# A third buffer for stored queries and keys, and earlier splits of the first output weight tiles, in a hybrid attention layer

### Which function is being tuned?

```python
h = rmsnorm(x, norm_attn_g)
proj = h @ w_in                      # dq | dk | dv | sq | sk | sv
dq, dk = partial_rope(dq), partial_rope(dk)
# A: differential attention, 4 heads with two score maps each, causal
p = softmax(where(causal, dq @ dk.T * scale, -inf))
a = p[map 0] - lam * p[map 1];  d_out = rmsnorm(a @ dv) * (1 - lambda_init)
# B: stick-breaking attention, 8 heads, strictly causal
z = sq @ sk.T * scale
s_out = rmsnorm((sigmoid(z) * prod_{s<j<t}(1 - sigmoid(z_tj))) @ sv)
x = x + concat(d_out, s_out) @ w_out
h2 = rmsnorm(x, norm_ffn_g)
x = x + (silu(h2 @ w_gate) * (h2 @ w_up)) @ w_down
return rmsnorm(x, final_norm_g)
```

### What does the change do?

- The finished queries and keys have three places in turn instead of two. The third lies where the two masks are put later.
- The output weight tiles 0, 1 and 2 are split at steps 20, 34 and 38 of attention instead of 43, 44 and 45. Tile 2 is loaded during attention, after the values of pair 6, instead of after the first six feed-forward weights. The three places of split tiles change their addresses, and the wait for the buffer of the first product moves from tile 0 to tile 1.
- Where a softmax row has one part, its sum is used directly instead of through a copy.

```diff
+OUTS = 3
-    out_parts = [at(f"out{s}", [P, 2, BLK], place + 8 * BLK * s, F32R) for s in range(2)]
+    out_parts = [at(f"out{s}", [P, 2, BLK], where, F32R) for s, where in enumerate((place, place + 8 * BLK, C["mask_room"]))]
-            sp.dma_start(dst, out_parts[o % 2][:, :, 0:width_of(o)].bitcast(F32)).then_inc(stored[o % 2], 16)
+            sp.dma_start(dst, out_parts[o % OUTS][:, :, 0:width_of(o)].bitcast(F32)).then_inc(stored[o % OUTS], 16)
-            if o >= 2:
-                act.wait_ge(stored[o % 2], 16 * (o // 2))
+            if o >= OUTS:
+                act.wait_ge(stored[o % OUTS], 16 * (o // OUTS))
             w = width_of(o)
-            act.activation(out_hi[o % 2][:, 0:w], raw[o % 2][:, 0:w], ACT.Copy).then_inc(out_hi_made, 1)
+            act.activation(out_hi[o % OUTS][:, 0:w], raw[o % 2][:, 0:w], ACT.Copy).then_inc(out_hi_made, 1)
...
             if g == K_RING + 1:
-                M["load_out"](sp)
+                M["load_out"](sp, (0, 1))
+            if g == K_RING + 3:
+                M["load_out"](sp, (2,))
...
+            parts = sums[:, 0:4:2]
             if e["t"]:
                 chain(dve.tensor_tensor(total[held], sums[:, 0:4:2], sums[:, 1:4:2], ALU.add))
-            else:
-                chain(dve.tensor_copy(total[held], sums[:, 0:4:2]))
-            chain(dve.reciprocal(inverse[held], total[held]))
-            chain(dve.scalar_tensor_tensor(out=ratio[held], in0=total[held][:, 0:1], scalar=neg_lam, in1=inverse[held][:, 1:2],
+                parts = total[held]
+            chain(dve.reciprocal(inverse[held], parts))
+            chain(dve.scalar_tensor_tensor(out=ratio[held], in0=parts[:, 0:1], scalar=neg_lam, in1=inverse[held][:, 1:2],
                                            op0=ALU.mult, op1=ALU.mult))
...
-O_SPLIT_AT = {(len(STEPS) - 5 + j if j < O_RING else len(STEPS) + 1 + j - O_RING): j for j in range(KC)}
+O_SPLIT_AT = {(20, 34, 38)[j] if j < O_RING else len(STEPS) + 1 + j - O_RING: j for j in range(KC)}
...
-    o_hi = [at(f"ohi{s}", [P, D_MODEL], 172 + 8 * s, F32R) for s in range(O_RING)]
-    o_lo = [at(f"olo{s}", [P, D_MODEL], 176 + 8 * s, F32R) for s in range(O_RING)]
+    o_homes = (188, 180, 172)
+    o_hi = [at(f"ohi{s}", [P, D_MODEL], w, F32R) for s, w in enumerate(o_homes)]
+    o_lo = [at(f"olo{s}", [P, D_MODEL], w + 4, F32R) for s, w in enumerate(o_homes)]
...
-        for j in range(2, 5):
+        for j in range(3, 5):
             load_out_chunk(sp, j)
...
         eng.wait_ge(o_loaded[j % 2], 16 * (j // 2 + 1))
-        if j == 0:
+        if j == 1:
             eng.wait_ge(M["turned"], 2 * (FIRST_DIFF + 2))
```

More of the change, by code:

```diff
@@ L201, in project_programs @@
     out_hi_made, out_lo_made = sem("out_hi"), sem("out_lo")
-    stored = [sem(f"stored{s}") for s in range(2)]
+    stored = [sem(f"stored{s}") for s in range(OUTS)]
     masks_loaded, masks_made, consts, pos_loaded, g_loaded = (sem(n) for n in ("masks_loaded", "masks_made", "consts", "pos_loaded", "g_loaded"))
@@ L211, in project_programs @@
     v_stored = C["v_stored"]
-    C["qk_stored"] = [(stored[s], 16 * (UNITS // 2)) for s in range(2)]
+    stores_of = lambda s: len(range(s, UNITS, OUTS))
+    C["qk_stored"] = [(stored[s], 16 * stores_of(s)) for s in range(OUTS)]
     seg_width = lambda g: OWN if g == OWN_SEG else BLK
@@ L323, in sync @@
                 load_w(i)
-        for s in range(2):
-            sp.wait_ge(stored[s], 16 * (UNITS // 2))
+        for s in range(OUTS):
+            sp.wait_ge(stored[s], 16 * stores_of(s))
         sp.dma_start(raw_masks[0][:], D["causal"]).then_inc(masks_loaded, 16)
@@ L602, in low_out @@
             dve.wait_ge(out_hi_made, o + 1)
-            dve.tensor_tensor(out_lo[o % 2][:, 0:w], raw[o % 2][:, 0:w], out_hi[o % 2][:, 0:w].bitcast(F32), ALU.subtract)\
+            dve.tensor_tensor(out_lo[o % OUTS][:, 0:w], raw[o % 2][:, 0:w], out_hi[o % OUTS][:, 0:w].bitcast(F32), ALU.subtract)\
                .then_inc(out_lo_made, 1)
@@ L1344, in load_out_chunk, with load_out @@
         sp.dma_start(o_raw[j % 2][:], D["w_out"][(j + STICKS) % PAIRS]).then_inc(o_loaded[j % 2], 16)
-    def load_out(sp):
-        for j in range(2):
+    def load_out(sp, chunks):
+        for j in chunks:
             load_out_chunk(sp, j)
@@ L1649, in build_program @@
         C = dict(ident=sb("ident_sb", [P, P]), ones=sb("ones", [P, P]),
-                 causal=sb("causal", [P, CHUNK], BF16), strict=sb("strict", [P, CHUNK], BF16),
+                 mask_room=nc.sbuf_base, causal=sb("causal", [P, CHUNK], BF16), strict=sb("strict", [P, CHUNK], BF16),
                  rstd_col=sb("rstd_col", [P, TILES + TOK_TILES]), exponent=sb("exponent", [P, 4]), g_attn=sb("g_attn", [P, KC]),
```

### What did one profiled run look like?

One profiled execution on the slowest core, in us unless ns is written; L12 is line 12 of the kernel. 1 busy time (PEld: TensorE's weight loads), 2 busy tenths in 40 slices (PEclk: granted clock), 3 DMA queues, 4 the chain that ended last, 5 costly groups with the idle time before them and its releaser, 6 DMA issues.

```text
span 789.9 us, 11354 instructions; the slowest of 8 cores (782.4 to 789.9 us)
## 1 busy us (share of the span) xinstructions
PE 751.7 (95%) x4384; PEld 658.5 (83%) x4384; DVE 430.0 (54%) x588; ACT 326.1 (41%) x569; POOL 143.2 (18%) x130
## 2 busy tenths in 40 slices
PE   4999988999999999999999999898999999999997
PEld 3878778888888888888879989787988999999996
DVE  4687776446765000200047987789456656656653
ACT  5654454111222211311236566778465435434433
POOL 1254520143322000000016555000012000000000
PEclk9999989999999999999999999999999999999999
DMA  6637367444365621139966877684353565555521
GB/s 193 187 112 222 122 216 244 123 114 149 121 178 160 226 79 43 53 78 237 264 198 135 186 195 177 153 219 155 110 171 102 195 194 176 187 191 183 182 87 53
DMA packets 65765, 125.77 MB, mean 159 GB/s; under 512 B 6928, under 2 KB 27152, under 8 KB 65584
## 3 DMA queue, kind: packets, MB, share of 16 engines
q1 hardware_dynamic: 63568, 123.50, 52.9%
q10 hardware_dynamic: 2048, 1.41, 0.7%
q0 software_dynamic: 96, 0.14, 0.1%
HBM read 95.24 MB, written 28.61 MB: 157 GB/s over the span
## 4 chain that ended last, share of the span: by engine, by line
PE 68%; DVE 6%; ACT 3%; issue 3%; POOL 2%; DMA 2%; ACTq 0%; DVEq 0%; POOLq 0%
PE out L739 10%; PE turn L739 10%; PE wide L701 8%; PE out L1635 8%; PE turn L1635 8%; PE wide L1410 8%; PE out L1036 4%; PE out L701 3%; PE wide L989 3%; PE wide L739 3%; PE turn L1021 2%; POOL a_attn L1261 2%; PE wide L1419 1%; DVE wide L1167 1%; DVE a_product L1157 1%
## 5 line engine op out<-in xcount | busy, mean ns | idle before, releaser
L701 PE MATMUL wide<-p_hhi,p_whi 128*128 128x512 f32 x184 | 75.2, 408 | 12.4 <-DVE p_wlo L546 8.9
L1444 DVE TENSOR_TENSOR f_wlo<-f_wraw,f_whi 128x1024 fp32r<-128x1024 f32 x66 | 77.3, 1220 | 11.0 <-ACT f_whi L1440 11.0
L1036 PEld LDWEIGHTS out<-a_v,a_attnt 128*128 128x128 f32 x576 | 69.8, 192 | 7.7 <-issue 5.0
L701 PE MATMUL wide<-p_hhi,p_wlo 128*128 128x512 f32 x184 | 73.3, 398 | 0.0
L1036 PE MATMUL out<-a_v,a_attnt 128*128 128x64 f32 (+1 forms) x576 | 69.6, 274 | 3.8 <-ACT a_attnt L1085 2.8
L701 PE MATMUL wide<-p_hlo,p_whi 128*128 128x512 f32 x184 | 73.2, 398 | 0.0
L451 ACT ACTIVATE p_out<-p_raw 128x512 fp32r<-128x512 f32 (+1 forms) x40 | 23.2, 585 | 112.5 <-DVE p_raw L598 87.0
L1440 ACT ACTIVATE f_whi<-f_wraw 128x1024 fp32r<-128x1024 f32 x66 | 65.1, 1043 | 0.0
L989 PE MATMUL wide<-a_k,a_q 128*128 128x512 f32 x192 | 54.9, 411 | 6.0 <-ACT a_probs L1077 6.0
L701 PEld LDWEIGHTS wide<-p_hhi,p_whi 128*128 128x128 f32 x184 | 35.4, 193 | 22.4 <-DVE p_wlo L546 8.9
L1085 ACT ACTIVATE a_attnt<-turn 128x512 f32<-128x512 f32 x72 | 39.2, 598 | 34.8 <-PE turn L1021 34.8
(11 more groups left out here) (199 smaller groups left out, 1843.8 us busy)
## 6 DMA issues: line engine op xcount, KB each, us to landing
k_scratch<-p_out SPq DMA_DIRECT2D x32, 512.0 KB, 3.6
a_k<-k_scratch SPq DMA_DIRECT2D x32, 512.0 KB, 10.4
f_wraw<-in_w_gate SPq DMA_DIRECT2D x22, 512.0 KB, 3.5
f_wraw<-in_w_up SPq DMA_DIRECT2D x22, 512.0 KB, 5.1
f_wraw<-in_w_down SPq DMA_DIRECT2D x22, 512.0 KB, 5.2
p_wraw<-in_w_qk SPq DMA_DIRECT2D x36, 256.0 KB, 5.2
p_xraw<-in_x_all SPq DMA_DIRECT2D x16, 512.0 KB, 5.4
v_scratch<-p_vout SPq DMA_DIRECT2D x32, 256.0 KB, 2.0
```

The costliest lines, as they stand in the source:

```text
L701: mm = pe.matmul(bank[o % BANKS][:, 0:w], w_part[s][:, c, :], h_part[:, c, :], start=(c == 0 and i == 0), stop=(c == KC - 1 and i == 2))
L1036: mm = pe.matmul(o_bank[n % 2][:, cols], attn_t[2 * (u["u"] % 2) + half][:, j * P:(j + 1) * P], v_sb[g % V_RING][:, u["c"] * CHUNK_TILES + ...
L1444: dve.tensor_tensor(w_lo[q % RING][:], w_raw[q % RING][:], w_hi[q % RING][:].bitcast(F32), ALU.subtract).then_inc(S["w_lo"], 1)
```

### What were the times without the change?

| | us |
|---|---|
| time, median of 2 runs | 795.0 (794.08 to 795.93) |
| the profiled execution's own time | 791.66 |
| its span, slowest core | 789.9 |
| spans of the 8 cores | 782.4 to 789.9 |
| TensorE busy (matmul) | 751.7 (95%) |
| VectorE busy | 430.0 (54%) |
| ScalarE busy | 326.1 (41%) |
| chain that ended last, TensorE's share | 68% |

### What did the forecast say?

TensorE was taken as busy nearly everywhere, so only its waits and lowered clock could yield time. 4.5 us from the projection and 2 us from the end of attention made 6.5 us off 795.0: 788.5 us, between 783 and 793.

### Did it help?

Faster: a run takes 0.64% less time than it did.

The changed kernel takes 787.6 us (median; 786.8 us the fastest), the kernel before, timed beside it again, 792.8 us. The ratio is 0.9936, 95% interval 0.9920 to 0.9951: about 5.1 us, or 0.6%, faster. The profiled execution's spans are 778.0 to 786.1 us on the eight cores, on average 782.1 us against 786.2 us before. Some executions, with the cores of one die at a lowered clock, took up to 871 us; the times and ratios here leave them out.

The account below looks back on a forecast made before the run.

Parts of the forecast that it names:

- 4.5 from the projection: Projection: of about 7 us in TensorE pauses and lowered clock, a third place for finished tiles gives 4.5 us back.
- 2 from the end of attention: End of attention: three half steps, 3.1 us together, leave the last-ending chain; 2 us net after part is given back.
- the split among the stick-breaking heads: Step 20 of attention: the moved split falls where TensorE is full and ought to be free.
- the own tokens' split: Projection, ScalarE: with no store wait ahead of it (5.96 us before), it starts when the tokens' load lands.
- 3.4 us of lowered clock: Projection: granted clock of 0.90 and 0.81 over 15 and 10 us around TensorE's gaps costs about 1.5 and 1.9 us.
- the 1.77 us for a weight: Projection: TensorE's later gap, waiting for a weight's low part; remains in part because it is a wait for a load.
- The splits at steps 34 and 38: Differential heads: these two splits still meet ScalarE and VectorE, which set the pace, and give back part of 3.1 us.
- The dropped copy: Softmax rows with one part: one tiny operation dropped in each of four places, counted as nothing.
- The forecast's rival: Projection gains nothing from shared transfer bandwidth; two differential-head splits add about 2.2 us each; near 798 us, no separate chance.

### Why was the prediction right in sum, and where its terms were off?

The forecast was 788.5 us, between 783 and 793, a gain of 6.5 us: 4.5 from the projection and 2 from the end of attention. Measured were 787.6 us and a gain of 5.1 us. Direction and size hold, but both terms were sized too large, and two steps were wrong: that the split among the stick-breaking heads is free, and that the own tokens' split starts when their load lands. That the time came within 1 us is partly luck: the forecast took its gain from 795.0 us, the median of two runs, and the kernel before, timed again beside the changed one, took 792.8 us, from which the same gain would have led to 786.3 us.

**The main cause.** The gain is the third place for finished queries and keys. Alone it makes the kernel 3.1 us faster (ratio 0.9961, 0.9935 to 0.9987); the rest of the change alone leaves the time where it was (1.0001, 0.9977 to 1.0026). The 2 us between 3.1 and 5.1 lie within these intervals. With two places ScalarE waits for stores, 18.4 us on core 1; behind these waits in its fixed order stands the split of the core's own tokens. TensorE paused 1.9 us for them, and its granted clock then fell to half, which made 0.87 on average of the cores between 100 and 125 us; in the changed kernel it is 0.99, 0.97 with the third place alone, and 0.95 in the changed kernel with tile 0 split at step 24. With the store waits of units 2 to 9 put back into the changed kernel, the pause was 1.89 us, the clock 0.86 and the projection stage 193.9 us (193.6 before, 190.6 after); with the waits from unit 10 on put back it was 191.2 us. The Trainium skill, "TensorE: Matmul & The Clock Gate", section "Architectural detail: the array is 16× 32×32, not 1× 128×128", has ScalarE and VectorE as strict first-in-first-out engines. The trace agrees: the own tokens' split stood behind a store wait of 5.96 us that it had no need of.

**The projection: right mechanism, its pauses mis-sized.** The forecast counted 3.4 us of lowered clock and 3.7 us of pauses, and expected 4.5 of these 7 us back. In the changed kernel most of the clock's part came back: over the eight cores the loss (one minus the granted clock, times the stretch's length) between 88 and 126 us went from 3.3 to 0.4 us. The pauses hardly did: all of TensorE's waits in the stage went from 6.4 to 6.1 us. The own tokens' pause shrank from 1.90 to 0.68 us, but the 1.77 us for a weight, of which the forecast expected a part to stay, stayed whole, and 1.12 us for another came up: a weight's load still takes 5.2 us in the median from issue to landing, and ScalarE's waits for weight loads went from 7.9 to 15.0 us on core 1. Nor did the own tokens' split start when their load landed, as the forecast had it. On every core it came right behind the split of a weight that had waited 4.72 us for TensorE to free its place. Measured for the stage: 3.0 us. Across 64 core executions of eight kernels, a fit of the stage's length gives 0.90 us for each us of clock loss and 1.20 us for each us of waiting, so 2.6 + 0.4 = 3.0 us from these two differences. The shares are those of one execution: in two other kernels with the same projection (the third place alone, and the changed kernel with tile 0 split at step 24) the loss was 0.8 and 1.4 us and the waits 5.6 and 4.8 us. From the average of the two kernels with two places (the kernel before, and the changed one with two) to that of the three with three, the loss went from 3.3 to 0.9 us, the waits from 6.4 to 5.5 us and the stage from 193.9 to 190.4 us; the fit makes 2.2 us of this the clock's and 1.1 us the waits'. That the clock makes most of the gain rests on this fit and on the clock's readings; no run changed the clock by itself.

**The split at step 20: the main step that failed.** The forecast held that the split of tile 0 among the stick-breaking heads would be free because TensorE is full there. It cost 2.1 us, the same on every core. That TensorE was full did not mean that it alone set the pace: ScalarE's gate, VectorE's scan, GpSimd's difference and TensorE's turn form a ring with little slack (0.05 us, in the kernel before, between the end of VectorE's last product and TensorE's use of it), and 0.95 us on ScalarE followed by 1.14 us on VectorE went through it in full, until TensorE waited 0.60 and 1.29 us. With the same split moved to step 24, where both engines still had 1.07 and 1.12 us of idle time left behind it, the stage took 256.8 or 256.9 us again on the cores with an undisturbed clock, and the following one did not grow (63.4 us on cores at full clock with either place of the split).

**The splits at steps 34 and 38.** The forecast let them give back part of the 3.1 us that left the end of attention. Only 1.14 us of these splits is in the chain now, and the stage gained 2.8 us, 0.8 us more than the chain's splits explain; that rest stays open, and it is not the clock, as cores at full clock differ by as much. So the end of attention gave more than was counted, the stick-breaking heads took it, and the net of 2 us came out near 0.7 (2.8 less 2.1); in the kernel with two places, the rest of the change without the third, it could not be told from none. The dropped copy was not tried apart; the 2.8 us contain it, though no such copy was in the chain before.

**The strongest way to a slower kernel.** The forecast's rival was that stores and weight loads share the transfers, so that the projection gains nothing, and that the two splits among the differential heads lengthen their chain by about 2.2 us each, which would have ended near 798 us. Weights did become the longer wait for ScalarE, but TensorE's waits in the stage did not grow (6.4 to 6.1 us), and of the two splits 1.14 us in all was in the chain.

### What carries over to other kernels?

A wait on an engine that is not the bottleneck is priced by what stands behind it in that engine's fixed order: here a store wait held up an input split, the late split paused TensorE for 1.9 us, and the lowered clock afterwards cost, by the fit above, more than the pause. Before work is moved to a stage because one engine is full there, look for the idle gaps of the engines that get the work; the same split cost 2.1 us at one step and nothing four steps later. When a wait is taken away, look for the next one at the same place, as the weights here, before its full length is counted as gain.

### What did the runs show of the hardware beyond what was expected?

The granted clock of TensorE fell after short pauses, and not always after the same ones. In the changed kernel eight cores have the same pauses of 0.7, 1.1 and 1.8 us in the projection; seven kept 1.00 between 100 and 125 us and one, the slowest, had 0.90. Over the profiled executions of all eight kernels, 64 core executions, TensorE paused 1.88 to 1.90 us for the own tokens in 19, and 18 of these had a clock of 0.80 to 0.86 in that stretch; it paused 0.74 us or less in 34, and 20 of these kept 1.00, the others had 0.86 to 0.96. Here the fall cost about what it takes in rate: in the differential heads of the changed kernel, core 0 had a clock of 0.96 over the first 42 us, a loss of about 1.7 us, and took 64.9 us for the stage, core 3 had 1.00 and took 63.3 us.

```profile
487.60:529.60 42.00, 37.89 (x236) 31.73 (x237) 33.24 (x61) 29.73 (x64) 3.27 (x8) 0.96 0.68 169
```

```profile
488.20:530.20 42.00, 37.88 (x245) 31.90 (x246) 34.66 (x64) 30.74 (x66) 3.26 (x8) 1.00 0.72 183
```

TensorE's busy time is the same in both, 37.9 us, though core 3's trace has nine more matmuls in it: busy time does not show a lowered clock here, the clock's own column does. The Trainium skill, "TensorE: Matmul & The Clock Gate", section "What's actually happening", has two states of the array's clock, an idle one at 1.2 GHz and a busy one at 2.4 GHz. The trace agrees: on core 1 of the kernel before, the clock reads 1.00 from 108 to 111 us and 0.50 from 112 to 118 us, so that means of 0.86 or 0.96 are mixtures of full and half rate.
